# Expert biases of a MoE layer: three bf16 parts on 96 partitions, or two split parts on 64

### What is the reference?

```python
def expert_block(args):
    xb, e = args                                  # a block of 128 token rows, its expert
    gu = xb @ w_gu[e] + b_gu[e]                   # 128x1024 @ 1024x2048, bias 2048
    gate, up = jnp.split(gu, 2, axis=-1)
    gate = jnp.minimum(gate, SWIGLU_LIMIT)
    up = jnp.clip(up, -SWIGLU_LIMIT, SWIGLU_LIMIT)
    glu = gate * jax.nn.sigmoid(SWIGLU_ALPHA * gate)
    return ((up + 1.0) * glu) @ w_down[e] + b_down[e]   # 128x1024 @ 1024x1024, bias 1024
```

### Which lines change?

The biases are kept in two parts, a rounded float32r one and the rest, each on 32 partitions. Gate's parts (and the first half of down's) lie on partitions 0 to 63, up's (and the second half of down's) on 64 to 127. A bank's bias is a matmul of 64 rows, and gate_up's four go in the order of banks 0, 2, 1, 3, so that neighbours use different halves of the partitions; down's two do as well. The selection matrices are float32r and 128x128, and lie in the memory of a mask that is no longer used. The table is made with three operations of VectorE in place of six. The loads of the raw biases are eight in place of six, of half the width.

```diff
-        b_raw = view(11264, 3 * D)
-        b_part = view(14336, 3 * D // 2).bitcast(BF16)[0:96, :]
+        b_raw = view(11264, 3 * D // 2)
...
-        q_mod = dist[:, 2 * P:2 * P + 96]
+        q_mod = dist[:, 2 * P:3 * P]
...
-        hot96 = sb("hot96", [96, 48], BF16)
+        hots = sb("hots", [P, 48])
         over_i = sb("over_i", [1, 17], I32)
-        sel_g, sel_d = sb("sel_g", [96, P], BF16), sb("sel_d", [96, P], BF16)
+        sel_g, sel_d = [nc.alloc_sbuf_tensor_at(name, [P, P], F32R, offset=future_at + 4 * P * n)
+                        for n, name in enumerate(("sel_g", "sel_d"))]
...
+        b_hl = nc.alloc_sbuf_tensor_at("b_hl", [P, 3 * D // 2], F32R, offset=area_at + 4 * 14336)
...
-            for j in range(3):
-                pool.dma_start(b_raw[32 * j:32 * j + 32, 0:2048], b_gu).then_inc(bias_in, 16)
-                pool.dma_start(b_raw[32 * j:32 * j + 32, 2048:3072], b_down).then_inc(bias_in, 16)
+            for j in range(4):
+                at, q = slice(32 * j, 32 * j + 32), j // 2
+                pool.dma_start(b_raw[at, 0:D], b_gu[:, q * D:(q + 1) * D]).then_inc(bias_in, 16)
+                pool.dma_start(b_raw[at, D:D + 512], b_down[:, q * 512:(q + 1) * 512]).then_inc(bias_in, 16)
...
             def choose_bias(sel, at, ready):
-                pool.tensor_copy(sel[:], hot96[:, at].broadcast_to((96, P))).then_inc(ready, 1)
+                pool.tensor_copy(sel[:], hots[:, at].broadcast_to((P, P))).then_inc(ready, 1)
...
-                for b in range(4):
-                    mm = pe.matmul(bank[b][:], sel_g[:], b_part[:, b * 512:b * 512 + 512], start=True, stop=False)
+                for b in (0, 2, 1, 3):
+                    at, cols = slice(64 * (b // 2), 64 * (b // 2) + 64), slice((b % 2) * 512, (b % 2) * 512 + 512)
+                    mm = pe.matmul(bank[b][:], sel_g[at, :], b_hl[at, cols], start=True, stop=False)
                 mm.then_inc(g_bias_used, 1)
...
                 for q in range(2):
-                    mm = pe.matmul(bank[4 + q][:], sel_d[:], b_part[:, 2048 + q * 512:2560 + q * 512], start=True,
-                                   stop=False)
+                    at = slice(64 * q, 64 * q + 64)
+                    mm = pe.matmul(bank[4 + q][:], sel_d[at, :], b_hl[at, D:D + 512], start=True, stop=False)
                 mm.then_inc(d_bias_used, 1)
...
-                v.wait_ge(bias_in, 16 * 6)
-                done(nc.vector.tensor_copy(b_part, b_raw[0:96, :]))
-                done(tt(b_raw[0:96, :], b_raw[0:96, :], b_part, ALU.subtract))
-                done(nc.vector.tensor_copy(b_part[32:64, :], b_raw[32:64, :]))
-                done(nc.vector.tensor_copy(b_part[64:96, :], b_raw[64:96, :]))
-                done(tt(b_raw[64:96, :], b_raw[64:96, :], b_part[64:96, :], ALU.subtract))
-                nc.vector.tensor_copy(b_part[64:96, :], b_raw[64:96, :]).then_inc(bias_ready, 1)
+                v.wait_ge(bias_in, 16 * 8)
+                done(nc.vector.tensor_copy(b_hl[:], b_raw))
+                for at in (slice(32, 64), slice(96, 128)):
+                    last = tt(b_hl[at, :], b_raw[at, :], b_hl[at, :].bitcast(F32), ALU.subtract)
+                last.then_inc(bias_ready, 1)
```

More of the change, by code:

```diff
@@ L191, in build @@
         future = sb("future", [P, S])
+        future_at = nc.sbuf_base - 4 * S
         iota_p = dist[:, 0:P]
         after = dist[:, P:2 * P]
-        q_mod = dist[:, 2 * P:2 * P + 96]
+        q_mod = dist[:, 2 * P:3 * P]
         hot_first = dist[:, 2 * P:2 * P + E]
@@ L596, in _ @@
             done(nc.gpsimd.memset(q_mod, 0.0))
-            for off in (-64, -32, 0, 32, 64, 96):
+            for off in (-96, -64, -32, 0, 32, 64, 96):
                 done(nc.gpsimd.affine_select(out=q_mod, in_=q_mod, compare_op=ALU.not_equal, fill=1.0,
-                                             base=off, pattern=[[1, 96]], channel_multiplier=-1))
+                                             base=off, pattern=[[1, P]], channel_multiplier=-1))
             nc.gpsimd.memset(flag[0:32, :], 0.0).then_inc(late_consts, 1)
@@ L1270, in _ @@
             pe.matmul(bank[4][:, 0:16], tab, sel16[:], start=True, stop=True)
-            pe.matmul(bank[5][0:96, 0:16], q_mod, sel16[:], start=True, stop=True)
+            pe.matmul(bank[5][:, 0:16], q_mod, sel16[:], start=True, stop=True)
             pe.matmul(bank[4][0:1, 32:48], eid[:], sel16[:], start=True, stop=True)
@@ L1662, in _ @@
             done(nc.vector.tensor_copy(dstf[:, 0:E], tabT[:, 0:E]))
-            done(nc.vector.tensor_copy(hot96[:, 0:E], hot_first[0:96, :]))
+            done(nc.vector.tensor_copy(hots[:, 0:E], hot_first))
             lists(0, E).then_inc(lists_ready, 1)
@@ L1678, in _ @@
             done(nc.vector.tensor_copy(dstf[:, E:48], bank[4][:, 0:16]))
-            done(nc.vector.tensor_copy(hot96[:, E:48], bank[5][0:96, 0:16]))
+            done(nc.vector.tensor_copy(hots[:, E:48], bank[5][:, 0:16]))
             done(nc.vector.tensor_copy(over_i[:], bank[4][0:1, 32:49]))
```

### What did one profiled run look like?

The page is one execution under the profiler, slowest core; times in us unless marked ns, Lnnn a source line. Parts: engine busy times, 40 slices in busy tenths (PEclk is TensorE's granted clock), DMA queues, the critical chain, the costliest instruction groups (busy, mean ns, idle before and its releaser), DMA issues.

```text
span 1718.2 us, 20912 instructions
## 1 busy us (share of the span) xinstructions
PE 1583.8 (92%) x7032; PEld 1244.9 (72%) x7032; DVE 1386.1 (81%) x1162; ACT 1130.4 (66%) x1173; POOL 335.1 (20%) x258
## 2 busy tenths in 40 slices
PE   3999989998699999999999999999999999999975
PEld 3678866745577878778787877878787787878762
DVE  4789934246589889898988989898898989889865
ACT  3544343324487877787787777788777778878751
POOL 1215200010102212221221222122223222211210
PEclk8999985597789999999999999999999999999997
DMA  9745210023578898998889999888989998898826
GB/s 350 229 141 201 98 62 1 0 80 123 211 298 334 333 358 347 352 357 344 324 338 359 344 362 355 350 330 335 363 340 364 350 349 335 342 346 340 347 106 254
DMA packets 97712, 478.98 MB, mean 279 GB/s; under 512 B 24264, under 2 KB 33584, under 8 KB 45360
## 3 DMA queue, kind: packets, MB, share of 16 engines
q1 hardware_dynamic: 86848, 456.76, 69.8%
q0 software_dynamic: 10832, 21.81, 3.5%
HBM read 474.84 MB, written 20.98 MB: 289 GB/s over the span
## 4 chain that ended last, share of the span: by engine, by line
PE 48%; DMA 20%; DVE 11%; ACT 11%; issue 7%; POOL 3%; POOLq 0%; ACTq 0%; SPq 0%; DVEq 0%
DMA expert_rows<-area,sidx 10%; DMA area<-xn_rows,gidx 8%; PE bank L1307 6%; PE bank L1306 6%; PE bank L1308 6%; ACT e_hi L703 5%; PE bank L1328 4%; PE bank L1329 4%; PE bank L1330 4%; ACT area L706 3%; PE bank L1190 2%; PE bank L1135 2%; POOL sidx L659 2%; PE bank L1156 2%; DVE w_lo L1429 1%
## 5 line engine op out<-in xcount | busy, mean ns | idle before, releaser
L1468 DVE TENSOR_TENSOR e_lo<-ring,e_hi 128x2048 fp32r<-128x2048 f32 x384 | 872.5, 2293 | 120.6 <-ACT e_hi L703 117.8
L703 ACT ACTIVATE e_hi<-ring 128x2048 fp32r<-128x2048 f32 x384 | 732.7, 1920 | 218.9 <-PE bank L1308 198.9
L1306 PE MATMUL bank<-e_hi,x_hi 128*128 128x512 f32 x1024 | 407.5, 398 | 1.5 <-DVE e_lo L1468 1.5
L1307 PE MATMUL bank<-e_lo,x_hi 128*128 128x512 f32 x1024 | 404.0, 395 | 0.0
L1308 PE MATMUL bank<-e_hi,x_lo 128*128 128x512 f32 x1024 | 402.8, 393 | 0.0
L1306 PEld LDWEIGHTS bank<-e_hi,x_hi 128*128 128x128 f32 x1024 | 193.5, 189 | 48.5 <-DVE e_lo L1468 2.4
L1307 PEld LDWEIGHTS bank<-e_lo,x_hi 128*128 128x128 f32 x1024 | 193.4, 189 | 42.1
L1308 PEld LDWEIGHTS bank<-e_hi,x_lo 128*128 128x128 f32 x1024 | 193.2, 189 | 41.6
L1328 PE MATMUL bank<-e_hi,act_hi 128*128 128x512 f32 x512 | 210.8, 412 | 4.9 <-DVE act_lo L1481 4.9
L1329 PE MATMUL bank<-e_lo,act_hi 128*128 128x512 f32 x512 | 203.8, 398 | 0.0
L1330 PE MATMUL bank<-e_hi,act_lo 128*128 128x512 f32 x512 | 203.3, 397 | 0.0
(11 more groups left out here) (245 smaller groups left out, 1996.2 us busy)
## 6 DMA issues: line engine op xcount, KB each, us to landing
ring<-in_w_gu SPq DMA_DIRECT2D x256, 1024.0 KB, 6.4
ring<-in_w_down SPq DMA_DIRECT2D x128, 1024.0 KB, 6.9
ring<-in_ada_w SPq DMA_DIRECT2D x24, 1024.0 KB, 7.3
ring<-in_w_in SPq DMA_DIRECT2D x9, 1024.0 KB, 6.1
ring<-expert_rows SPq DMA_DIRECT2D x6, 1024.0 KB, 10.7
ring<-in_w_o SPq DMA_DIRECT2D x4, 1024.0 KB, 7.4
ring<-in_w_in SPq DMA_DIRECT2D x10, 256.0 KB, 5.2
xs<-in_x SPq DMA_DIRECT2D x4, 512.0 KB, 5.1
```

Source lines behind the costliest of these rows:

```text
L703: return nc.scalar.activation(dst, src, ACT.Copy, scale=scale)
L1306: pe.matmul(bank[b][:], x_hi[:, c, :], hi, start=False, stop=False)
L1307: pe.matmul(bank[b][:], x_hi[:, c, :], lo, start=False, stop=False)
L1468: tt(e_lo[c % PARTS][:], raw(period.raw_slot(c)), e_hi[:, c % PARTS, :].bitcast(F32), ALU.subtract).then_inc(lo_ready, 1)
```

### How long did it take before?

| quantity | value |
|---|---|
| median of three runs | 1724.37 us (1715.86 to 1729.37) |
| the profiled execution | 1720.0 us, span 1718.2 us |
| TensorE matmul busy | 1583.8 us, 92% of the span, 7032 instructions |
| VectorE busy | 1386.1 us, 81% |
| ScalarE busy | 1130.4 us, 66% |
| GpSimd busy | 335.1 us, 20% |
| mean granted TensorE clock | 0.935 of full speed |
| DMA | 478.98 MB, mean 279 GB/s |
| chain that ended last | PE 48%, DMA 20%, DVE 11%, ACT 11%, issue 7%, POOL 3% |

### What happened to the run time?

The edit cost 0.52% of the run time.

Over 20 runs of each the kernel before takes 1729.6 us and the changed one 1738.65 us (medians). The ratio is 1.0052, with a 95% interval of 1.0027 to 1.0076: about 9 us slower, small but outside the noise. The forecast was 1713 us. The 1724.37 us that it started from were three of these 20 runs of the kernel before, whose median is 5.2 us higher.

The account below looks back on a forecast made before the run. TensorE was taken to bound the experts. Of 22 us saved by pairing bias matmuls, 14.5 survive the waits and some 75%, 11 us, imperfect overlap; with the shorter table, 1724 less 11.5 gives 1713 us, between 1702 and 1726.

Parts of the forecast that it names:

- the expected gain: Whole kernel: 11.5 us off 1724, of which 11 from overlapping bias matmuls in the experts.
- What bounds the experts: Experts: TensorE, busy nearly without a gap; in 16 items it waits for gathered rows, 41.3 us in all.
- That 64-row matmuls on opposite halves of the partitions overlap: Elsewhere in this kernel: alternating halves took 0.35 us per matmul, one half 0.49 per 512 columns.
- That a pair then costs one step of 0.22 us, so that an item saves 0.68 us: Experts' bias matmuls: two steps saved in gate_up, one in down; 22 us over 32 items.
- The expected 22 us: Experts: 0.68 us saved per item over 32 items, before deductions for waits and imperfect overlap.
- the 11.5 that were counted on with the table: Whole kernel: 11 us from paired bias matmuls, plus a little from VectorE's shorter table.
- what is saved ahead of a wait is worth nothing: 16 waiting items: gate_up's saving only lengthens the wait, down's 0.23 us stays; 14.5 us left in all.
- the shorter bias table on VectorE gives little: Bias table on VectorE: little gain, as TensorE was occupied meanwhile and waited 0.64 us for it.
- The strongest rival, exposed weight loads at 1742 us: Experts: pairs don't overlap, 198 float32 weight loads, 0.09 us longer, add 18 us; slower by over 1% had 0.08.

### Why was the prediction wrong?

It had 1713 us, a gain, and the change made the kernel 0.5% slower, 1738.65 against 1729.6 us. Of the 26 us between forecast and result, 11.5 are the expected gain that isn't there and 9 the loss in its place; both are explained below. The other 5 are the start: the three runs that it began from gave 1724.37 us, twenty gave 1729.6.

**What bounds the experts: right.** In every second of their items (blocks of 128 token rows) TensorE has no gap, and in the others it waits only for the gathered rows.

**That 64-row matmuls on opposite halves of the partitions overlap: right.** The two of a pair start within 5 ns of one another in the trace and end together. The Trainium skill says the same, in "TensorE: Matmul & The Clock Gate", Part 3: Packing small matmuls, where matmuls in different row groups run concurrently.

**That a pair then costs one step of 0.22 us, so that an item saves 0.68 us: this is the step that failed.** The overlap was taken from a stretch of 64-row matmuls only, and even that stretch, with short waits for ScalarE in it, had 0.70 us for two matmuls, where two on one half took 0.98: nearer to three quarters than to one half. Here one or two pairs stand alone between matmuls over 128 rows, and the way in and out costs what the overlap gives. The pair starts 0.2 us behind the last transpose in place of 0.11, the next pair or product follows 0.33 to 0.43 us behind it, and the second product 0.34 us behind the first. From the last transpose to the second product gate_up's four bias matmuls went from 1.23 to 1.21 us, down's two from 0.78 to 0.97. With all six over 128 rows and the changed table kept, down's place took 0.81 us, so it is the 64-row tiles and not the data type or its loads that cost there. The Trainium skill has a rule for it, in "TensorEngine Tiling (Array Packing)", Key Properties: changing the tiling mode drains the engine. The trace agrees: the 128-row weights behind a pair are loaded only 0.42 us after it starts, where otherwise they are loaded while the matmul before streams. So the bias places of an item cost some 0.18 us more, and don't save 0.68. That an item without a wait still takes 36.28 us in place of 36.30 is luck: its other products stand 0.19 us closer together, for a reason that no run shows. The expected 22 us, and the 11.5 that were counted on with the table, are not there.

**That what is saved ahead of a wait is worth nothing: right in its direction, but a wait was taken to cost just its length, and that step failed as well.** Behind some of the waits, of 2.2 to 3.4 us, TensorE is granted half its clock for a stretch, and the item then takes 40.6 to 40.9 us on average in place of 38.9. More time at half the clock is the main cause of the measured outcome: by the granted clocks of all runs 261 us in the changed kernel against 241, worth 8 to 10 us by the estimate from the runs, and the kernels differ by 9. In the two traces 4 of 15 waiting items were so slowed before and 7 after, and their extra time, 6.8 and 13.9 us, makes up the difference of the 30 items, 7.3 us. Without it both traced executions (1720.0 and 1727.09 us) would have taken 1713 us; that this is the forecast is chance. With five filling matmuls of 1.13 us per item ahead of the wait, which take up part of the idleness, the changed kernel took 1721.64 us in place of 1738.65, and its time at half the clock fell to 210 us. And with the rows gathered one step earlier, so that TensorE never waits, the kernel before and the changed one took 1674.97 and 1673.91 us: the 0.5% is gone.

**That the shorter bias table on VectorE gives little: right.** It fell from 13.9 to 4.5 us and won some 1.1 us, where 0.64 was expected, because TensorE was the busy one.

**The strongest rival, exposed weight loads at 1742 us:** close to the measured time, but not by its way. It had six exposed loads of 0.09 us in every item. What was exposed was the change of tile height, 0.18 us in an item, which closer products gave back; the 9 us came from the clock.

What stays open is why the changed kernel meets half the clock more often. Over the traces the count goes with the mean wait: it was 1 of 12 waits at 1.2 us, 4 of 15 at 2.5, 7 and 6 of 15 at 2.6, 12 at 3.9, 15 at 4.5 and 14 at 4.7. But waits of 2.2 to 2.9 us were followed by half the clock in some items and not in others. It is not the 64-row matmuls alone, since the kernel before without any gate_up bias, which has none, had it behind every wait (1758.37 us). Nor is it a slightly longer wait alone: the changed kernel's waits are longer by 0.1 us, as TensorE comes to them 0.12 us earlier, but those of the kernel before with one bias matmul less are longer by 0.16 us, and it was faster (1720.1 us, with 233 us at half the clock). Nor do the rows come later: their gather was held up in one of 15 waiting items before and in two after, and none of these three was followed by half the clock.

### What carries over to other kernels?

Small matmuls on opposite halves of the partitions pay where many stand in a row; between matmuls over 128 rows one pair lost 0.19 us here and two pairs broke even, so cost it from the last full-height matmul ahead of it to the second behind. Before counting what less work ahead of a wait brings, look at the granted clock behind that wait: less work can cost more than it saves, and some useless matmuls can be a gain. Better still, take the wait away: issuing the gather one step earlier was worth 3.3% of either kernel's time.

### What did the runs show of the hardware that was not expected?

- Leaving out four matmuls of 512 columns per item made the kernel before 1.65% slower (1758.37 us); adding five to the changed one made it 17 us faster.
- A gather that GpSimd starts while VectorE subtracts is held up until that subtraction has ended. The instruction takes 1.04 us or up to 3.2. In all eleven traces each of the 117 long ones among the experts began while the subtraction that makes a low part (2.3 us) was running, and ended 0.91 to 0.94 us after it; of those that began ahead of it none was long, and of those that began within it only seven were short, all within 0.05 us of its start. So a shift of 0.1 us can put off the rows by nearly 2 us: they land 8.7 us behind the start of a short one and 10.5 behind that of a long one (waiting items of these two kernels). The first two rows are of the kernel before, the others of the same without gate_up's bias, where the waits were 4.5 us:

```profile
913.73 1.04 POOL L629 DMA_INDIRECT area<-xn_rows,gidx  x1 [0.27 <-POOL gidx L647]
913.77 2.29 DVE L1468 TENSOR_TENSOR e_lo<-ring,e_hi 128x2048 fp32r<-128x2048 f32 x1 [0.36 <-ACT e_hi L703]
...
999.46 2.29 DVE L1467 TENSOR_TENSOR e_lo<-ring,e_hi 128x2048 fp32r<-128x2048 f32 x1 [0.22 <-ACT e_hi L703]
999.56 3.11 POOL L629 DMA_INDIRECT area<-xn_rows,gidx  x1 [0.27 <-POOL gidx L647]
```

- With all bias matmuls over 128 rows, where GpSimd makes a second copy behind every gather, it is not the copy that puts off the rows: behind gathers of 1.04 us TensorE waited 2.6 to 3.2 us, behind those of 3.16 us 4.3 to 5.2.
- The spacing of full-height matmuls isn't quite constant. In items without a wait it is 0.227 us in places and 0.230 to 0.236 in others, and which of them differs between the kernels: behind the second product the rest of gate_up took 21.77 us before and 21.67 after, and the rest of down 10.93 and 10.84. That 0.19 us is what balances the 0.18 that the bias matmuls lost. With all bias matmuls over 128 rows they took 21.54 and 10.67, and the item was down to 35.89 us. In the kernel before without gate_up's bias they took 21.78 and 10.93, so it isn't that bias alone. The kernels also keep their small tables in different places of memory, and what sets the spacing wasn't tried.
